# Gate projections by seven products in place of eight, beside attention, and a reordered entry to the experts

## The chip, the cores and the metric

The kernel runs on one core of a Trainium2 chip. The metric is the device time of one execution in microseconds (us). An execution of about 3.8 ms is compared with others by its median; differences under 0.2% (7.6 us) are not told apart.

## What is computed

Two transformer-like blocks over 1024 tokens of width 1024, in float32. The change touches two places. In the first block, each token is sent to two of 32 experts, whose rows are gathered in blocks of 128:

```python
buf = jnp.zeros((n_blocks * MOE_BLOCK, d), tok.dtype).at[dest].set(tok[token_of])
gate, up = jnp.split(xb @ e_w_in[e], 2, axis=-1)
return (jax.nn.silu(gate) * up) @ e_w_out[e]
```

In the second block, one projection of the normalised input gives the inputs of four mixers and, as its last 4096 columns, four gates per output column; the mixers, attention among them, do not need the gates, which weigh their outputs afterwards:

```python
u = h @ w_in[l]
c_q, c_kv, k_r, u_pool, z, xbc, dt, lru_g, lru_x, gates = jnp.split(u, pts, axis=-1)
y_a = mla_mixer(c_q, c_kv, k_r, cos, sin, ...)
gates = jax.nn.sigmoid(gates.reshape(b, s, N_BRANCH, D_MODEL))
merged = gates[:, :, 0] * (y_a @ w_branch[l, 0]) + ...
```

## The kernel before

Every float32 product is made of three matmuls (lines 100, 101, 102, `product3`): each operand is split into a rounded high part and a low remainder, and high x high, high x low and low x high are added in one PSUM bank. The rounding and the subtraction are instructions of their own.

**Bridge and experts.** The bridge (`Bridge`, trace names `br_`, `brl_`, `moe_`) ends the first block's mixer, writes the token rows to DRAM (`h2rows`), chooses the experts and works out for each token the slot in the sorted list. The first two blocks' lists are made on chip: VectorE marks which token stands in each slot (`mark`, `mark_next`, line 1946), TensorE turns the marks into indices (`listing`, line 1615), and GpSimd gathers the rows with an indirect DMA (line 1530). Then comes a barrier of all engines, and `experts` (trace names `ex_`). There GpSimd first scatters all token numbers to their slots in DRAM (`slots`, line 2126, 16 indirect DMAs), waits until they are there, and from then on loads each block's indices (line 2118) and gathers its rows (line 2121). ScalarE rounds the weights (line 2194), VectorE makes the remainders (line 2248); three raw buffers of 2 MB each hold gate, up and output weights in turn. TensorE works on block b in the order: transpose the rows of block b+1 (line 2145), up-projection of b, gate projection of b+1, output projection of b.

**Projection and attention.** `Projection` (object `F`, banks 5 to 7 of PSUM) makes 60 output tiles of 128 columns: 28 for the mixers, then 32 of gates. A tile is two units of 24 matmuls (8 blocks of the width, 3 matmuls each, 512 tokens). Weights arrive as 512 KB tiles on SyncE's queue; GpSimd rounds (line 2622) and subtracts (line 2624); ScalarE moves a finished unit out of PSUM (`take`, line 2671); SyncE stores the tile. The 28 mixer tiles are done just before `Attention` begins; all 32 gate tiles are made inside it, as filling: 9 units before the loop, then half units of 12 matmuls in the loop. The loop goes over 8 heads and 8 blocks b of 128 queries. In step n, by a written order, TensorE does: transposes of the probabilities of n (line 3262), scores of n+1 (line 3224), filling, probabilities times values of n (line 3272). Meanwhile VectorE takes the row maximum of the scores of n+1 (lines 3413 to 3420), ScalarE the exponentials (line 3324), and VectorE scales the output of n (`at_o`, line 3442). The filling covers this chain:

```python
self.fills = [2 - b % 2 for b in range(self.QB)]
F.halves(pe, self.fills[b])
```

At each head's last step the query of the next head (line 3205) and two more halves follow; in heads 1, 3, 5 and 7 also the transposes of the pair's outputs (line 3230), which need `at_o` of that step. Before the loop ScalarE waits for the state-space mixer's output to be stored, issues attention's loads, takes four units (line 2671) and then squares for the norms (line 3311).

Of the kernel before, what the change touches and what calls it, by code (L numbers as in the profile page):

```python
# [8 lines left out]
F32 = mybir.dt.float32  # L9
# [7 lines left out]
P = 128  # L17
D = 1024
# [1328 lines left out]
class Bridge:  # L1347
# [17 lines left out]
    def small(self, m):  # L1365
        self.idx, self.tok = m.sb("idx", [P, 2], I32), m.sb("tok", [P, NCX, 16], I32)
        self.owner, self.pairs = m.sb("owner", [P, NBLK + 2], I32), m.sb("pairs", [P, 1], I32)

    def keep(self, m):

        self.raw = [m.sb(f"raw{j}", [P, 4 * D]) for j in range(2)]
        self.rows_in = [m.sb(f"rows_in{j}", [P, D]) for j in range(2)]
        self.raw_in, self.x_in = m.sems("raw_in", 3), m.sems("x_in", 2)

    def room(self, s):
        self.row = [s.sb(f"row{j}", [P, D]) for j in range(2)]
# [13 lines left out]
        self.lt = s.sb("lt", [NG + NE, BANK])  # L1390
# [100 lines left out]
    def gpsimd(self, pool):  # L1491
# [36 lines left out]
        for b in range(2):  # L1528
            pool.wait_ge(self.idx_out, b + 1)
            G.indirect_dma_start(out=self.rows_in[b][:], out_offset=None, in_=self.R["h2rows"],  # L1530
                                 in_offset=bass.IndirectOffsetOnAxis(ap=self.idx[:, b:b + 1], axis=0)).then_inc(self.x_in[b], 16)

    def tensor(self, pe):
# [76 lines left out]
        def listing(b):  # L1610
# [3 lines left out]
            for c in range(NCX):  # L1614
                mm = T.matmul((self.banks[1], self.sm)[b][:, 0:1], self.marks[:, c, :], self.tokf[:, c:c + 1], start=c == 0, stop=c == NCX - 1)
# [38 lines left out]
        listing(1)  # L1654

    def scalar(self, act):
# [144 lines left out]
        for ch in range(4, NCX):  # L1801
            rows(ch)
        soft(1)

    def vector(self, dve):
# [127 lines left out]
        def mark():  # L1933
# [129 lines left out]
        mark_next()  # L2063
        soften(1)
        dve.wait_ge(self.listed, 2)
        V.tensor_copy(self.idx[:, 1:2], self.sm[:, 0:1]).then_inc(self.idx_out, 1)
        blocks()
        weigh(1)


def experts(nc, A, R, C, B):
# [3 lines left out]
    with Stage(nc, "ex") as s:  # L2075
        owner, pairs, raw_in, x_in = B.owner, B.pairs, B.raw_in, B.x_in
        raw = [*B.raw, s.sb("raw2", [P, U])]
        wh, wl = ({u: s.sb(f"{n}{u}", [P, U], F32R) for u in "guo"} for n in ("wh", "wl"))
# [6 lines left out]
        idx_in, scattered, stored = s.sem("idx_in"), s.sem("scattered"), s.sems("stored", 2)  # L2085
        (carried, rounded, left, used, turned, xh_done, xl_done, silu, hid_done, h_turned, hh_done, hl_done, taken) = (s.sem(n) for n in (
            "carried", "rounded", "left", "used", "turned", "xh_done", "xl_done", "silu", "hid_done", "h_turned", "hh_done", "hl_done", "taken"))
        turn = lambda t: t.rearrange("p (k t) -> p k t", t=P)
        half = lambda t, x: t[:, x * 2 * D:(x + 1) * 2 * D]
        with nc.Block() as block:  # L2090
# [24 lines left out]
            def _(pool):  # L2115
                def gather(b, j):
                    pool.wait_ge(carried, b - 1)
                    pool.dma_start(idx[j][:], R["slots"][bass.ds(b * SLOT, SLOT), :]).then_inc(idx_in, 16)
                    pool.wait_ge(idx_in, (b - 1) * 16)
# [4 lines left out]
                for c in range(NCX):  # L2124
                    for k in range(2):
# [2512 lines left out]
```

## Time and profile before

| | |
|---|---|
| runs | 3819.82, 3821.53, 3821.96 us; median 3821.53 us |
| profiled execution | 3822.48 us, span 3820.8 us, mean granted clock 0.956 |
| busy in the span | PE 3473.8 us (91%), PEld 2772.4 (73%), DVE 2424.8 (63%), ACT 1581.6 (41%), POOL 1121.3 (29%) |
| stages, us from the span's start | bridge from 684, experts 892 to 1631, join and mixers to 2140, attention 2140 to 2762, rest to 3821 |

PE is TensorE's matmuls, PEld its weight loads, DVE VectorE, ACT ScalarE, POOL GpSimd, SP SyncE. A matmul of 512 columns is pipelined: its duration in the rows is longer than the spacing from one start to the next.

### The profile page before, as it was taken

To read this page: it belongs to the slowest core of one execution; us is meant where nothing else is said; L and a number is where in the kernel's file an instruction comes from. 1 tells how busy PE (TensorE), PEld (TensorE's weight loads), DVE (VectorE), ACT (ScalarE), POOL (GpSimd) and SP (SyncE) were. 2 spreads that over 40 slices of the span, in tenths; PEclk is the share of its full clock that TensorE was granted. 3 is DMA by queue.
4 is the path that set the end of the run, shared out by engine and by line. 5 is a ranking of instruction groups with operands and counts; after the bars stand their busy time and mean duration, and the time that the engine had idled before them with its cause. 6 is when DMAs were issued, how large, how long until landed. Compare 5 with 4: busy or idle time off the path is not lost. (4 is left out here: it accounts for less than half of the span.)

```text
span 3820.8 us, 44308 instructions
## 1 busy us (share of the span) xinstructions
PE 3473.8 (91%) x16308; PEld 2772.4 (73%) x16308; DVE 2424.8 (63%) x2813; ACT 1581.6 (41%) x2197; POOL 1121.3 (29%) x675
## 2 busy tenths in 40 slices
PE   7899988595999999968989899999889889999997
PEld 3678777464888888846677667777777678878876
DVE  5569557646888888866656222222246488877778
ACT  4322234444777777734221222222232342234444
POOL 1232220135111111143331212222143455545442
PEclk9899999796999999989999999999999999999999
DMA  5312246646899999954421311111153524478854
GB/s 191 110 50 82 104 143 216 223 156 255 354 404 406 404 403 407 393 193 145 156 105 56 127 47 67 59 67 63 55 210 132 190 96 154 153 275 279 266 169 138
DMA packets 225015, 716.70 MB, mean 188 GB/s; under 512 B 26832, under 2 KB 61488, under 8 KB 208720
## 3 DMA queue, kind: packets, MB, share of 16 engines
q1 hardware_dynamic: 184000, 620.37, 44.6%
q10 hardware_dynamic: 31056, 64.28, 4.5%
q0 software_dynamic: 9792, 29.81, 2.0%
q8 instruction: 106, 1.74, 0.2%
q14 instruction: 61, 0.50, 0.0%
HBM read 573.48 MB, written 140.89 MB: 187 GB/s over the span
## 5 line engine op out<-in xcount | busy, mean ns | idle before, releaser
L100 PE MATMUL m_b<-b_high,m_high 128*128 128x512 f32 x960 | 403.5, 420 | 7.7 <-POOL m_low L2624 6.6
L102 PE MATMUL m_b<-b_high,m_low 128*128 128x512 f32 x960 | 377.0, 393 | 0.0
L101 PE MATMUL m_b<-b_rest,m_high 128*128 128x512 f32 x960 | 376.5, 392 | 0.0
L2622 POOL TENSOR_TENSOR m_high<-m_raw,m_one 128x1024 fp32r<-128x1024 f32 x60 | 119.7, 1995 | 759.8 <-PE m_b L102 681.8
L3918 POOL TENSOR_TENSOR t_wl<-t_buf,t_wh 128x512 fp32r<-128x512 f32 x136 | 194.9, 1438 | 240.7 <-ACT t_wh L4049 240.6
L100 PE MATMUL zs_z<-zs_hs,zs_high 128*128 128x512 f32 (+1 forms) x584 | 228.1, 391 | 8.8 <-DVE zs_hs L310 8.3
L2671 ACT ACTIVATE m_ob<-m_b 128x512 f32<-128x512 f32 x120 | 71.0, 596 | 374.3 <-PE m_b L102 338.2
L100 PE MATMUL t_b<-b_high,t_wh 128*128 128x512 f32 x544 | 215.1, 395 | 10.9 <-POOL t_wl L3918 10.9
L100 PEld LDWEIGHTS m_b<-b_high,m_high 128*128 128x128 f32 x960 | 182.2, 190 | 56.0 <-issue 10.2
L101 PE MATMUL zs_z<-zs_hs,zs_high 128*128 128x512 f32 (+1 forms) x584 | 220.3, 377 | 0.0
L102 PE MATMUL zs_z<-zs_hs,zs_low 128*128 128x512 f32 (+1 forms) x584 | 220.3, 377 | 0.0
L101 PEld LDWEIGHTS m_b<-b_rest,m_high 128*128 128x128 f32 x960 | 182.3, 190 | 45.0 <-issue 8.1
L101 PE MATMUL t_b<-b_rest,t_wh 128*128 128x512 f32 x544 | 213.2, 392 | 0.0
L102 PE MATMUL t_b<-b_high,t_wl 128*128 128x512 f32 x544 | 213.0, 391 | 0.0
L2248 DVE TENSOR_TENSOR ex_wlo<-moe_raw,ex_who 128x2048 fp32r<-128x2048 f32 x78 | 178.7, 2293 | 50.4 <-ACT ex_who L2194 49.7
L102 PEld LDWEIGHTS m_b<-b_high,m_low 128*128 128x128 f32 x960 | 181.6, 189 | 39.4
L2248 DVE TENSOR_TENSOR ex_wlg<-ex_raw,ex_whg 128x2048 fp32r<-128x2048 f32 x78 | 178.8, 2293 | 42.0 <-ACT ex_whg L2194 41.8
L4049 ACT ACTIVATE t_wh<-t_buf 128x512 fp32r<-128x512 f32 x136 | 85.8, 631 | 262.0 <-PE t_b L102 77.6
L2248 DVE TENSOR_TENSOR ex_wlu<-moe_raw,ex_whu 128x2048 fp32r<-128x2048 f32 x78 | 178.1, 2284 | 4.0 <-ACT ex_whu L2194 4.0
L428 POOL TENSOR_TENSOR zs_high<-zs_raw,zs_one 128x1024 fp32r<-128x1024 f32 x29 | 58.9, 2030 | 413.7 <-PE zs_z L102 408.5
L3442 DVE TENSOR_SCALAR at_o<-m_b,at_sm 128x64 f32<-128x64 f32 x64 | 18.2, 284 | 228.9 <-PE m_b L3272 201.8
L2194 ACT ACTIVATE ex_whu<-moe_raw 128x2048 fp32r<-128x2048 f32 x78 | 149.4, 1918 | 28.9 <-PE ex_pu L102 26.0
(707 smaller groups left out, 9467.7 us busy)
## 6 DMA issues: line engine op xcount, KB each, us to landing
moe_raw<-in_expert_w SPq DMA_DIRECT2D x79, 2048.0 KB, 10.2
ex_raw<-in_expert_w SPq DMA_DIRECT2D x39, 2048.0 KB, 10.5
t_raw<-in_w_ff SPq DMA_DIRECT2D x192, 256.0 KB, 3.6
m_raw<-in_w_ug SPq DMA_DIRECT2D x60, 512.0 KB, 4.4
t_buf<-hid SPq DMA_DIRECT2D x112, 256.0 KB, 4.4
hid<-t_x SPq DMA_DIRECT2D x96, 256.0 KB, 2.3
yrows<-ex_y ACTq DMA_DIRECT2D x38, 512.0 KB, 10.7
gates<-m_ob SPq DMA_DIRECT2D x32, 512.0 KB, 2.8
```

The lines of the kernel that those rows point to most:

```text
L100: nc.tensor.matmul(out, w[0], x[0], start=first, stop=False)
L101: nc.tensor.matmul(out, w[0], x[1], start=False, stop=False)
L102: return nc.tensor.matmul(out, w[1], x[0], start=False, stop=last)
L428: g.tensor_tensor(self.high[j][:], self.raw[j][:], self.one[:].broadcast_to([P, D]), ALU.mult).then_inc(self.rounded, 1)
L2194: S.activation(half(wh[u], x_), half(raw[slot], x_), ACT.Copy).then_inc(rounded, 1)
L2248: V.tensor_tensor(half(wl[u], x_), half(raw[slot], x_), half(wh[u], x_).bitcast(F32), ALU.subtract).then_inc(left, 1)
L2622: g.tensor_tensor(W.high[j][:], W.raw[j][:], W.one[:].broadcast_to([P, D]), ALU.mult).then_inc(W.rounded, 1)
L2671: self.nc.scalar.activation(self.ob[n % 2][:, c * BANK:(c + 1) * BANK], self.banks[m % len(self.banks)][:], ACT.Copy).then_inc(self.taken, 1)
L3442: V.tensor_scalar(self.o[p % 2][:, b, h % 2 * VH:(h % 2 + 1) * VH], ps[4][:, n % 2 * P:n % 2 * P + VH], sm[:, 1:2], None, ALU.mult).then_i ...
L3918: G.tensor_tensor(self.wl[:, f % 4], self.source(f), self.wh[:, f % 4].bitcast(F32), ALU.subtract).then_inc(self.split, 1)
L4049: S.activation(self.wh[:, f % 4], self.source(f), ACT.Copy).then_inc(self.rounded, 1)
```

## The change

**Gates.** A new class `Gates` (object `G`) makes the gates by Strassen's scheme. Weights (output half r, width half c) and input (width half, token half) are cut into 2 x 2 blocks; seven products instead of eight, each for 16 pairs of output tiles: 112 products of 12 matmuls, one kind after the other (ONE, TWO, SIX, SEVEN, FOUR, FIVE, THREE). `F` keeps only the 28 mixer tiles. Sums of weight blocks are made by GpSimd (up to two additions of 128x512 a product); one of them goes to DRAM and back (`gate_sum`). Partial sums go to DRAM and back (`gate_part`): SyncE loads them, VectorE adds PSUM to them, SyncE stores them or the finished gates. Sums of input blocks are made in place by VectorE in 16 pieces (`transform`), in heads 0 to 3 at b = 4 to 7. Product ONE is copied by ScalarE.

```diff
-        self.fills = [2 - b % 2 for b in range(self.QB)]
+        self.fills = [1 + (b in (4, 6)) for b in range(self.QB)]
+    PAIRS = 16
+    ONE, TWO, SIX, SEVEN, FOUR, FIVE, THREE = range(7)
+    WEIGHTS = (((0, 0, 1),), ((0, 1, 1),), ((1, 0, 1), (1, 1, 1), (0, 0, -1)), ((0, 0, 1), (1, 0, -1)), ((1, 1, 1),), ((1, 0, 1), (1, 1, 1)), ((0, 1, 1), (None, None, -1)))
+    FROM = ((None,), ("one",), ("one",), ("u2",), ("u3",), ("u3", "u2"), ("u4",))
+    INTO = (("one",), ((0, 0),), ("u2",), ("u3",), ((1, 0),), ((1, 1), "u4"), ((0, 1),))
+    RING, AHEAD, READ_AHEAD = 4, 3, 2
...
+    def step(self, sp, f):
+        self.keep_sum(sp, f + 1)
+        self.weights(sp, f + self.AHEAD)
+        self.read(sp, f + self.READ_AHEAD)
+        self.store(sp, f)
...
+    def halve(self, pool, f):
...
+        for i in range(1, len(terms)):
+            landed(i)
+            g.tensor_tensor(raw, raw, self.raw[at(i)], ALU.add if terms[i][2] > 0 else ALU.subtract).then_inc(self.summed, 1)
+            pool.wait_ge(self.summed, self.sums[f] - len(terms) + 1 + i)
+        if f >= self.RING:
+            pool.wait_ge(self.used, f - self.RING + 1)
...
+        g.tensor_tensor(self.wh[j], raw, W.one[:].broadcast_to([P, BANK]), ALU.mult).then_inc(self.rounded, 1)
+        pool.wait_ge(self.rounded, f + 1)
+        g.tensor_tensor(self.wl[j], raw, self.wh[j].bitcast(F32), ALU.subtract).then_inc(self.split, 1)
...
+    def multiply(self, pe, count):
+            pe.wait_ge(self.split, f + 1)
+            if f < 3:
+                pe.wait_ge(self.F.taken, 2 * N_U - 3 + f + 1)
+            elif f - 3 < self.PAIRS:
+                pe.wait_ge(self.copied, f - 3 + 1)
+            else:
+                pe.wait_ge(self.added, f - 3 - self.PAIRS + 1)
...
+    def add(self, dve, count):
+        for f in range(self.out, min(self.out + count, self.total)):
+            for slot, _, n in self.uses[f]:
+                dve.wait_ge(self.part_in[slot], 16 * (n + 1))
+            dve.wait_ge(self.used, f + 1)
+            for slot, _, _ in self.uses[f]:
+                ins = self.nc.vector.tensor_tensor(self.part[slot], self.part[slot], self.bank(f), ALU.subtract if x == self.FOUR else ALU.add)
...
+    def transform(self, dve):
+        st.then(V.tensor_tensor(y, terms[0][0], terms[1][0], ALU.add))
+        for b, sign in terms[2:]:
+            st.then(V.tensor_tensor(y, y, b, ALU.add if sign > 0 else ALU.subtract))
+        V.tensor_copy(high[k], y).then_inc(self.t_high, 1)
+        V.tensor_tensor(low[k], y, high[k].bitcast(F32), ALU.subtract).then_inc(self.t_low, 1)
...
     def tensor(self, pe):
-        F.multiply(pe, 4)
+        G.multiply(pe, 8)
-        F.multiply(pe, 3)
+        G.multiply(pe, 6)
-        F.multiply(pe, 1)
+        G.multiply(pe, 2)
-        F.multiply(pe, 1)
+        G.multiply(pe, 2)
-            F.halves(pe, self.fills[b])
+            G.multiply(pe, self.fills[b])
-                F.halves(pe, 2)
+                G.multiply(pe, 2)
     def scalar(self, act):
-        F.take(act, 4)
+        G.copy(act, 8)
-            take(self.fills[b])
-                take(2)
     def vector(self, dve):
             st.then(V.reciprocal(sm[:, 1:2], sm[:, 0:1]))
+            G.add(dve, self.fills[b])
+            if h < 4 and b >= 4:
+                G.transform(dve)
             dve.wait_ge(self.summed, n + 1)
+            if last:
+                G.add(dve, 2)
```

VectorE, attention, head 0, from the scaling of block 3's output to that of block 4 (`at_mx` row maximum, `at_sm` sums, `m_ob` partial sums, `b_high`/`b_rest` the input's halves, `at_t` the new sum); before:

```order
L3442 TENSOR_SCALAR at_o<-m_b,at_sm 128x64
L3413 TENSOR_TENSOR m_b<-m_b,all_cutq 128x128
L3417 TENSOR_REDUCE at_mx<-m_b 128x1
L3418 TENSOR_REDUCE at_mx<-m_b 128x1
L3419 TENSOR_TENSOR at_mx<-at_mx 128x1
L3420 TENSOR_SCALAR at_mx<-at_mx 128x1
L3436 TENSOR_TENSOR at_sm<-at_sm 128x1
L3437 RECIPROCAL at_sm<-at_sm 128x1
L3442 TENSOR_SCALAR at_o<-m_b,at_sm 128x64
```

and, between the last two of these, now:

```order
L2899 TENSOR_TENSOR m_ob<-m_ob,m_b 128x512 x2
L2917 TENSOR_TENSOR at_t<-b_high,b_rest 128x512
L2919 TENSOR_TENSOR at_t<-at_t,b_high 128x512
L2919 TENSOR_TENSOR at_t<-at_t,b_rest 128x512
L2919 TENSOR_TENSOR at_t<-at_t,b_high 128x512
L2919 TENSOR_TENSOR at_t<-at_t,b_rest 128x512
L2921 CAST b_high<-at_t 128x512
L2923 TENSOR_TENSOR b_rest<-at_t,b_high 128x512
L3680 TENSOR_SCALAR at_o<-m_b,at_sm 128x64
```

Two additions and one piece of seven operations stand ahead of `at_o`, and so ahead of the next row maximum.

**Entry to the experts.** A third list is made in the bridge (`mark_next(2)`, `listing(2)`), so block 2's rows are gathered from an index on chip. Of the 16 scatters four are issued in the bridge, behind the two gathers. ScalarE rounds the first gate and up weights in the bridge, ahead of its last softmax, into memory shared with the bridge's weights; VectorE's `blocks` moves ahead of the second index.

```diff
+            self.scatter(b)
+        act.wait_ge(self.used, self.NU)
+        for j, u in enumerate("gu"):
+            act.wait_ge(self.raw_in[j], 16)
+                S.activation(high[u][:, cut], self.raw[j][:, cut], ACT.Copy).then_inc(self.e_rounded, 1)
         soft(1)
...
-        mark_next()
+        mark_next(1)
         soften(1)
+        mark_next(2)
+        blocks()
         dve.wait_ge(self.listed, 2)
         V.tensor_copy(self.idx[:, 1:2], self.sm[:, 0:1]).then_inc(self.idx_out, 1)
-        blocks()
         weigh(1)
+        dve.wait_ge(self.listed, 3)
+        V.tensor_copy(self.idx[:, 2:3], self.lb[:, 0:1]).then_inc(self.idx_out, 1)
...
-                for x_ in range(2):
-                    high("g", 0, 0, x_)
                 rows_high(0, 0)
-                for x_ in range(2):
-                    high("u", 1, 0, x_)
```

GpSimd from the bridge's gathers to the first blocks of the experts (`moe_rows_in` rows, `moe_idx` index on chip, `ex_idx` index from DRAM; the branch is the stage's barrier); before:

```order
L2114 UNCONDITIONAL_BRANCH
L2126 DMA slots<-moe_tok,all_dest 6400x16 x16
L2129 TENSOR_TENSOR ex_carry<-all_ones 128x1
L2118 DMA ex_idx<-slots 128x16
L2121 DMA moe_rows_in<-h2rows,ex_idx 128x1024
```

and now:

```order
L1544 DMA moe_rows_in<-h2rows,moe_idx 128x1024
L1381 DMA slots<-moe_tok,all_dest 6400x16 x2
L1544 DMA moe_rows_in<-h2rows,moe_idx 128x1024
L1381 DMA slots<-moe_tok,all_dest 6400x16 x2
L2142 UNCONDITIONAL_BRANCH
L1381 DMA slots<-moe_tok,all_dest 6400x16 x2
L2157 DMA moe_rows_in<-h2rows,moe_idx 128x1024
L1381 DMA slots<-moe_tok,all_dest 6400x16 x10
L2160 TENSOR_TENSOR ex_carry<-all_ones 128x1
L2146 DMA ex_idx<-slots 128x16
L2149 DMA moe_rows_in<-h2rows,ex_idx 128x1024
```

Block 2's gather now stands behind two scatters of the stage and not behind all sixteen; the first that needs the list in DRAM is block 3.

## Rows read from the trace of the kernel before

**Rows 1.** Windows: stage, busy time of each engine (instructions), granted clock, DMA share, GB/s.

```profile
core 0: us, PE busy (x) PEld busy (x) DVE busy (x) ACT busy (x) POOL busy (x), PEclk, DMA share, GB/s
952.00:1631.00 679.00, 667.57 (x3106) 543.78 (x3104) 588.77 (x333) 528.06 (x371) 89.19 (x109) 1.00 0.97 391
...
2236.00:2762.00 526.00, 511.83 (x2531) 401.91 (x2529) 131.63 (x442) 141.78 (x353) 110.83 (x52) 1.00 0.17 60
```

**Rows 2.** Timeline of PE, experts, rows of block 2: start, length, [idle before <-releaser].

```profile
951.27 1.97 PE L2145 MATMUL ex_px<-all_ident,moe_rows_in 128*128 128x128 f32 x8 [16.26 <-DMA moe_rows_in<-h2rows,ex_idx]
```

**Rows 3.** Timeline of POOL, entry to the experts.

```profile
893.50 1.01 POOL L2126 DMA_INDIRECT slots<-moe_tok,all_dest  x1 [6.61 <-POOLq L48]
...
924.43 2.49 POOL L2126 DMA_INDIRECT slots<-moe_tok,all_dest  x1 [0.30 <-issue]
...
935.22 0.59 POOL L2118 DMA_DIRECT2D ex_idx<-slots  x1 [0.84 <-POOL ex_carry L2129]
...
943.25 1.02 POOL L2121 DMA_INDIRECT moe_rows_in<-h2rows,ex_idx  x1 [0.15 <-POOL ex_carry L2120]
```

**Rows 4.** Timeline of ACT, end of the bridge and first rounding of the experts.

```profile
882.03 0.22 ACT L1724 ACTIVATE br_e<-br_e 128x20 f32<-128x20 f32 x1 [7.96 <-DVE br_e L1922]
893.06 3.71 ACT L2194 ACTIVATE ex_whg<-moe_raw 128x2048 fp32r<-128x2048 f32 x2 [10.80 <-PEq L48]
```

**Rows 5.** Timeline of PE, filling in attention, starts twelve matmuls apart.

```profile
2244.39 0.39 PE L100 MATMUL m_b<-b_high,m_high 128*128 128x512 f32 x1
...
2247.11 0.39 PE L100 MATMUL m_b<-b_high,m_high 128*128 128x512 f32 x1
```

**Rows 6.** Waits of the loop, 2236 to 2762: total us, times, longest.

```profile
PE m_b L3262 <- ACT at_pr L3324: 12.0, 8, 2.2
```

**Rows 7.** Timeline of ACT, SP and POOL, start of attention.

```profile
2157.74 1.09 ACT L2671 ACTIVATE m_ob<-m_b 128x512 f32<-128x512 f32 x2 [12.74 <-issue]
...
2168.68 1.15 ACT L3311 ACTIVATE at_pT<-at_cq 128x512 f32<-128x512 f32 x2 [1.93 <-DMA at_pT<-in_w_uv]
...
2144.53 1.89 POOL L2622 TENSOR_TENSOR m_high<-m_raw,m_one 128x1024 fp32r<-128x1024 f32 x1 [20.26 <-PE m_b L102]
...
2158.85 0.32 SPq L2677 DMA_DIRECT2D gates<-m_ob  x1
2159.22 0.43 SPq L2611 DMA_DIRECT2D m_raw<-in_w_ug  x1
...
2169.27 1.89 POOL L2622 TENSOR_TENSOR m_high<-m_raw,m_one 128x1024 fp32r<-128x1024 f32 x1 [9.48 <-DMA m_raw<-in_w_ug]
```

**Rows 8.** Timeline of PE and ACT, head 0, blocks 4 to 6.

```profile
2271.70 1.22 PE L3272 MATMUL m_b<-at_v,at_pT 128*128 128x64 f32 x10
...
2274.63 0.69 PE L100 MATMUL m_b<-b_high,m_high 128*128 128x512 f32 x1
...
2278.97 0.93 PE L3262 MATMUL m_b<-all_ident,at_pr 128*128 128x128 f32 x7
...
2278.17 0.20 ACT L3324 ACTIVATION_READ_ACCUMULATOR at_pr<-m_b,at_mx 128x1 f32 x1
```

**Rows 9.** Timeline of DVE, an addition of 128x512, both operands in SBUF.

```profile
2085.63 0.69 DVE L3012 TENSOR_TENSOR sdb_S<-sdb_S,sd_tot 128x512 f32<-128x512 f32 x1
```

**Rows 10.** Timeline of DVE and POOL in the last stage, operations that meet.

```profile
3205.56 1.67 DVE L4298 TENSOR_TENSOR t_x<-t_x,t_buf 128x512 f32<-128x512 f32 x1
...
3205.01 1.68 POOL L3918 TENSOR_TENSOR t_wl<-t_buf,t_wh 128x512 fp32r<-128x512 f32 x1 [3.76 <-ACT t_wh L4049]
```

**Rows 11.** Groups of POOL, 2236 to 2762: busy us, mean ns | idle before.

```profile
L2624 POOL TENSOR_TENSOR m_low<-m_raw,m_high 128x1024 fp32r<-128x1024 f32 x26 | 61.6, 2369 | 2.0
L2622 POOL TENSOR_TENSOR m_high<-m_raw,m_one 128x1024 fp32r<-128x1024 f32 x26 | 49.2, 1894 | 377.6 <-PE m_b L102 377.6
```

**Rows 12.** DMA issues of the page: KB each, us from issue to landing.

```profile
t_buf<-hid SPq DMA_DIRECT2D x112, 256.0 KB, 4.4
...
yrows<-ex_y ACTq DMA_DIRECT2D x38, 512.0 KB, 10.7
```

More of the change, by code:

```diff
@@ L1375, in room, with expert_halves @@
+    def expert_halves(self):
+        high, low = (t[:].rearrange("p k t -> p (k t)") for t in (self.mixh, self.mixl))
+        return ({u: t[:, x * 4 * D:(x + 1) * 4 * D] for x, u in enumerate("gu")} for t in (high, low))
     def room(self, s):
-        self.row = [s.sb(f"row{j}", [P, D]) for j in range(2)]
-        self.L, self.em, self.top = s.sb("L", [P, NCX, NG + NE]), s.sb("em", [P, NCX, NE]), s.sb("top", [P, NCX, 8])
+        room, by_expert = self.late_rows, lambda x: x.rearrange("p (c e) -> p c e", e=NE)
+        self.row, self.shift, self.lt = [room[:, 0:D], room[:, D:2 * D]], room[:, 2 * D:3 * D], room[0:NG + NE, 3 * D:3 * D + BANK]
+        self.em, self.both = by_expert(room[:, 3 * D + BANK:3 * D + BANK + NCX * NE]), by_expert(room[:, 4 * D - NCX * NE:4 * D])
+        self.top = s.sb("top", [P, NCX, 8])
@@ L3283, in tensor @@
                     score(n + 1)
-        F.settle()
+        G.multiply(pe, G.total)
     def scalar(self, act):
-        S, ps, F = self.nc.scalar, self.ps, self.F
+        S, ps, F, G = self.nc.scalar, self.ps, self.F, self.gates
         for e in self.earlier:
@@ L3314, in scalar @@
             S.activation(self.rs[w][:], self.rs[w][:], ACT.Sqrt).then_inc(self.rooted, 1)
-        F.take(act, 3)
+        G.copy(act, 6)
         for c in range(self.QB):
@@ L3335, in pair @@
             act.dma_start(self.R["y"][p], self.yT[:]).then_inc(self.stored, 16)
[L3337 removed]
+        G.copy(act, 2)
         weigh(0)
         weights(1)
[L3340 to L3346 removed]
         for n in range(MH * self.QB):
@@ L3479, in _ @@
                 lru.constants(sp)
-                for n in range(N_UG):
+                for n in range(N_U):
                     if n >= 2:
@@ L3489, in _ @@
                     ssd.load(sp, n)
-                for n in range(N_UG - 2, N_UG):
+                    if n == N_U - 2:
+                        for f in range(G.AHEAD):
+                            G.weights(sp, f)
+                for n in range(N_U - 2, N_U):
                     F.landed(sp, n)
+                for f in range(G.total):
+                    G.step(sp, f)
+                G.over(sp)
                 att.over(sp)
@@ L3497, in _ @@
                 join.gpsimd(pool_, lambda n: F.halve(pool_, n))
-                for n in range(2, N_UG):
+                for n in range(2, N_U):
                     F.halve(pool_, n)
+                for f in range(G.total):
+                    G.halve(pool_, f)
             @block.tensor
```

245 lines of the change are left out of this document (200 added, 45 removed).

## The prediction

> **What bounds the kernel now.** I read the windows by stage first. In the experts PE and the DMA engines are both full (667.57 of 679 us, DMA 0.97); in attention only PE is (511.83 of 526 us, DMA 0.17) [rows 1]. So in both places time comes only out of PE's work or PE's waits. Then PE's timeline at each place. In the experts one idle stretch stands out, 16.26 us until the rows of block 2 have landed [rows 2]; GpSimd's timeline shows why: 16 scatters from 893.50 to 926.9, their landing, an index load from 935.22, a gather from 943.25 [rows 3]. In attention PE waits for the softmax only once a head, 8 times, 12.0 us in all [rows 6]; everything else is hidden by the filling. Twelve matmuls of filling take 2.72 us (2247.11 less 2244.39), 0.2267 us each [rows 5].
>
> **The change part by part.**
>
> *Products.* Before, 64 gate units of 24 matmuls, 1536; now 112 products of 12, 1344. Ahead of the loop the count is the same (9 units, 18 products), so the 192 go out of the loop, where PE is the bound: 192 x 0.2267 = **43.5 us less**, if the thinner filling still covers the softmax. Most steps now have 12 matmuls instead of alternately 24 and 12. The steps that had 12 already show what is left over: the scores of block 6 were begun before 2274.63, the exponentials were read at 2278.37, PE came for them at 2278.97 [rows 8]: 0.60 us of slack. At smaller b the row maximum and the exponentials are shorter, so I take no loss there; two fillings at b = 4 and 6 leave 2.7 us more. ScalarE's unit moves leave the loop; it was not waited for, so nothing.
>
> *Additions of partial sums on VectorE.* One of 128x512 per product, 0.69 us [rows 9], two in FIVE. It starts when the filling ends; PE then does the value matmuls, transposes and scores before the next row maximum can begin, 2.93 us at b = 4 (2271.70 to 2274.63) [rows 8] and about 1 us at b = 0. An addition and `at_o` take about 1.0 us: zero, covered by these.
>
> *Pieces of input sums.* Sixteen, in heads 0 to 3, b = 4 to 7. With waits 0.72 us an operation (0.69 plus issue) [rows 9]: 7 operations, 5.0 us, in head 0; 5 operations, 3.6 us, in heads 1 to 3. At b = 4 the next maximum waits for 0.7 (addition), the piece T and 0.3 (`at_o`), against 2.93 us of PE work and 0.60 of slack: PE loses T - 2.5. That is 2.5 + 3 x 1.1 = 5.8 us; with about 1 us at the last step of heads 1 and 3, where the pair's transposes wait for `at_o`, **8 us** at the least. But GpSimd halves weights at the same time. Where an operation of VectorE with both inputs in SBUF meets one of GpSimd, one waits for the other: 1.67 and 1.68 us [rows 10], where an addition alone is 0.69 [rows 9]. If each piece meets three to four GpSimd operations at about 1 us, T is 8.5 and 7.1 us: b = 4 costs 6.0 + 3 x 4.6 = 20, b = 5 (two fillings follow, T - 6) 2.5 + 3 x 1.1 = 6, the last steps of heads 1 and 3 about 4 each: **34 us**. GpSimd is busy less than half the time with kinds of two operations, more with SIX: I take **20**, in the middle.
>
> *GpSimd and SyncE as feeders.* Halves of 128x512 cost half of 1894 and 2369 ns [rows 11]: 2.1 us for kinds of one block. A sum costs one more subtraction's price, 1.2: SIX 4.5, SEVEN, FIVE, THREE 3.3. PE takes a product every 5 us on average ((526 - 43.5) / 94 in the loop), every 3.5 to 4.5 at b = 0 to 3. Only SIX is near. There SyncE, in one order, keeps the sum, waits for it to land, loads three blocks, reads and stores; a landing is 4.4 us at most by the nearest row [rows 12]. Bounds: nothing (three products of lead), or 16 products at 0.75, 12 us. I take **3**.
>
> *Start of attention.* PE leaves the last mixer unit at 2144.5, ScalarE comes to the first copy at 2157.74, and squares begin at 2168.68 when the loads are in [rows 7]. Three PSUM banks held three units (16.4 us); now three products, 8.2 us, so PE stands from 2152.7 to 2158.4. The other five products need 13.6 us and a copy 0.6: squares at 2172.6, 4 us late at the least. SyncE loads products 4 to 7 only as copies are stored, among ScalarE's loads: a store at 2158.85 and a load at 2159.22, 1 MB together, took until 2169.27 [rows 7]. If the weights of product 7 land at 2174, then 2.1 to halve, 2.7 to multiply, 0.6 to copy: 11 us late. All that follows hangs on the squares. I take **8**, nearer the row. The Trainium skill (DMA: Bandwidth & Descriptors, Queues, rings and completion order) says that a DMA engine takes turns between the queues packet by packet; by that SyncE's queue would have half of the engines, at half of the 391 GB/s of [rows 1] I estimate 1 MB in 5.4 us, not 10.4, the start 6 us late and the total 2 us lower. The row decides.
>
> *Entry to the experts.* Block 2's gather stands behind two scatters: 16.3 us of waiting go [rows 2]. ScalarE's rounding, 3.71 us for each of two weights, goes into its 7.96 us of idling ahead of the softmax [rows 4]: covered, and worth half of the gate's rounding, 2 us, at the first product. The two scatters behind the second gather, 2.06 us each ((924.43 - 893.50) / 15), make GpSimd the last at the barrier; it was idle 6.61 us there [rows 3]: 0 to 4 us, I take 1.5. Next late: block 3's rows. Thirteen indirect DMAs from 895 end at 922; landing and carry as before 8.7 us (926.5 to 935.22), index 8.0, gather 8.0 [rows 2, 3]: 946.6. Block 2 would begin at 951.3 - 17 + 18.4 = 952.7 (679 us hold 37 of the 38 blocks [rows 1, 12]). So it is in time by 6 us: **17 us less**, bounds 9 (if it is not) and 19.
>
> *Sum.* -43.5 - 17 + 20 + 3 + 8 = -29.5. The profiled execution took 3822.5 us, 1.0 above the median of 3821.5: 3793 in its own time, **3792 us** against the median. With every bound at its good end -50.5 (3771), at its bad end +4.5 (3826).
>
> **The rivals.**
>
> *The input sums are hidden.* VectorE and GpSimd seldom meet: 8 instead of 20 and no loss in feeding: 3777. For it: GpSimd idles 377.6 us before its rounding in the loop [rows 11]. Against: its new work is released by the same end of filling as the piece. Chance 0.20.
>
> *The feed is the new bound.* GpSimd and SyncE lag in SIX (12 instead of 3) and the start costs 11 instead of 8, with a few us in the two-block kinds: 3807. For it: 4.5 us against 3.5 to 4.5 at small b. Against: lead of three products. Chance 0.20.
>
> *Block 3's rows become the wait.* 8 us of the 17 come back: 3800. The margin is 6 us on four chained landings. Chance 0.10.
>
> *The thin cover breaks: slower.* VectorE waits in order for each partial sum's landing, and the next row maximum stands behind it. If a sum's store, landing and read (4.4 us each [rows 12]) come late in most of the 40 steps with one filling (five a head), each costs the lateness less 0.60. Beyond 29.5 / 40 = 0.74 us a step over the slack the gain is gone; at 1.5 us a step, 60 us: 3852. For it: no slack above 0.60 was seen at b = 5. Against: the read is issued two products ahead, about 10 us, and DMA share is 0.17 [rows 1]. Chance 0.10.
>
> **How the numbers follow.** The forecast has 0.40. No change is within 7.6 us (0.2%, about what a measurement of this kernel can tell). Faster: 0.37 of the forecast, 0.20, 0.14 of the feed, 0.09 of block 3: 0.80. Same: 0.03, 0.05 and 0.01: 0.09. Slower: the thin cover 0.10 and 0.01 of the feed: 0.11. The range, 3772 to 3817, reaches from the good end of the bounds to a little past the feed's case; it leaves out the thin cover and the worst end.
>
> **What would show it.** Right: 1344 gate matmuls; PE's wait for block 2's rows gone, block 2's start near 952; squares near 2168 + 8 less the earlier shift; idle of PE before the transposes (`at_pr`) grown in heads 0 to 3, at b = 4 above all, and not in heads 4 to 7. Wrong: waits of VectorE for `gate_part` landings, of PE for the halves of SIX over 12 us, idle of PE in heads 4 to 7, or a new wait for rows at block 3.

## The result and the profile after

| | median, us | runs | lowest to highest |
|---|---|---|---|
| before | 3821.7 | 4 | 3819.8 to 3826.0 |
| after | 3848.1 | 4 | 3844.3 to 3853.1 |

The ratio is 1.0067, with a 95% interval of 1.0053 to 1.0081: 26 us slower, where 30 us faster were forecast, and 31 us above the range's upper end. The two profiled executions (spans 3820.8 and 3845.5 us), cut at the same places:

| stretch of the span, us | before | after | difference | forecast |
|---|---|---|---|---|
| to the end of the experts | 1630.6 | 1613.5 | -17.1 | -17 |
| mixers, to attention's first instruction | 522.9 | 518.3 | -4.6 | 0 |
| entry of attention, to the first transposes of the loop | 88.2 | 103.8 | +15.6 | +8 |
| loop, to the last value matmul | 517.0 | 544.8 | +27.8 | -20.5 |
| all behind it, to the last work of an engine | 1058.2 | 1061.3 | +3.0 | 0 |

The second row is no effect of the change: over the kernels of this study this stretch took 518.0 to 523.0 us, also where nothing in it differed. Nor is the first row good to the tenth: in the thirteen kernels that share the new entry that stretch ended between 1607.6 and 1615.9 us, a spread that is mostly there when the experts begin (891.0 to 898.0 us). The loss lies in two places, the entry of attention and the loop.

The windows of the changed kernel that answer to [rows 1] (stretch, busy time of each engine, granted clock, DMA share, GB/s): the experts, the loop, then heads 1, 2 and 4. The first window begins 8 us behind block 2's rows (935.97), so its length is not to be set against that of [rows 1].

```profile
core 0: us, PE busy (x) PEld busy (x) DVE busy (x) ACT busy (x) POOL busy (x), PEclk, DMA share, GB/s
944.00:1613.50 669.50, 658.51 (x3072) 535.80 (x3070) 585.72 (x332) 523.38 (x369) 83.75 (x107) 1.00 0.99 400
2235.00:2781.00 546.00, 490.25 (x2315) 374.32 (x2316) 308.61 (x640) 108.16 (x294) 324.81 (x264) 0.96 0.62 203
...
2301.00:2383.00 82.00, 68.79 (x306) 50.55 (x307) 50.48 (x91) 14.31 (x40) 52.30 (x42) 0.94 0.68 221
2383.00:2471.00 88.00, 67.62 (x290) 50.06 (x289) 47.15 (x87) 13.18 (x36) 59.39 (x47) 0.88 0.59 189
...
2543.00:2602.00 59.00, 57.70 (x288) 45.25 (x288) 27.45 (x67) 13.01 (x36) 27.73 (x24) 1.00 0.51 164
```

Head 4 is what was forecast for all heads: 59.1 us where 64.5 stood, 5.4 less, and 24 matmuls at 0.2267 us are 5.44. Heads 1 and 2 took 81.5 and 88.1. Against a clean head (59.1, and 63.4 where the pair's work follows) the eight heads are 6.5, 18.1, 29.0, 8.8, 0, 0.7, 6.6 and 1.7 us late, 71.4 in all; less the 43.5 of the products that is 27.9, the loop's loss to 0.1 us. Products of kind SIX (32 to 47) run from head 1's third step into head 2's fifth.

The waits of the changed kernel in the loop: total us, times, longest. SyncE's queue (SPq) is shown for heads 1 and 2 alone.

```profile
PE m_b L100 <- POOL m_low L2854: 30.6, 15, 5.1
PE m_b L3506 <- ACT at_pr L3568: 18.0, 13, 2.2
...
DVE at_kr L2899 <- DMA at_kr<-gate_part: 15.0, 4, 4.6
...
DVE m_ob L2899 <- DMA m_ob<-gate_part: 11.6, 5, 4.5
...
SPq L2780 <- DMA gate_sum<-at_graw: 39.3, 8, 5.7
SPq L2780 <- DMA gate_sum<-m_raw: 36.4, 8, 5.3
```

Before, PE waited for the softmax, 12.0 us [rows 6], and next to nothing else (0.5 us). Now its waits are some 56 us, most of them for GpSimd's halves, and behind those stands SyncE: 16 times, once in each SIX product, it waits for the landing of the sum that it has just stored, 75.7 us together, 4.7 on average and 5.7 at the longest. SyncE's issues in head 2 (start, length):

```profile
2386.80 0.43 SPq L2797 DMA_DIRECT2D gate_sum<-m_raw  x1
2392.62 0.81 SPq L2790 DMA_DIRECT2D m_raw<-in_w_ug  x2
2393.47 0.43 SPq L2790 DMA_DIRECT2D at_graw<-in_w_ug  x1
2394.00 0.38 SPq L2811 DMA_DIRECT2D m_ob<-gate_part  x1
2394.42 0.43 SPq L2824 DMA_DIRECT2D gate_part<-m_ob  x1
2394.90 0.43 SPq L2797 DMA_DIRECT2D gate_sum<-at_graw  x1
2400.38 0.33 SPq L2790 DMA_DIRECT2D at_graw<-in_w_ug  x1
```

A sum is stored at 2386.80, the next loads go out at 2392.62; three loads, a read and a store follow, and behind these on the same queue the next sum, at 2394.90, which is landed by 2400.38, when the next load goes out. From the first such store (2310.05) to the sixteenth (2425.36) the period is 7.7 us, where the steps want a product every 4.9 (59.1 / 12).

PE in the same place (start, length, idle before), and windows of 4 us with the granted clock. The first matmul of a product comes 2.95 us late, the next ones follow 0.43 us apart, where 0.23 stood in [rows 5]: PE had been busy for 1.05 of the 4 us before, the granted clock was at its lower level, 0.50, and the product took 5.1 us instead of 2.7.

```profile
2386.43 0.79 PE L100 MATMUL m_b<-b_high,m_high 128*128 128x512 f32 x1 [2.95 <-POOL m_low L2854]
2387.02 0.63 PE L101 MATMUL m_b<-b_rest,m_high 128*128 128x512 f32 x1
2387.45 0.63 PE L102 MATMUL m_b<-b_high,m_low 128*128 128x512 f32 x1
```

```profile
2383.00:2387.00 4.00, 1.05 (x4) 0.58 (x3) 1.55 (x5) 0.84 (x3) 3.22 (x3) 0.68 0.61 174
2387.00:2391.00 4.00, 4.00 (x11) 3.10 (x10) 0.00 (x0) 0.00 (x0) 1.51 (x2) 0.50 0.82 289
```

Over the loop this is about a third of the loss. The windows of the eight heads before, summed:

```profile
sum 518.00, PE 507.24 PEld 398.30 DVE 130.75 ACT 139.02 POOL 110.83; mean PE 63.40 PEld 49.79 DVE 16.34 ACT 17.38 POOL 13.85
```

PE was busy 507.24 us; without the products' 43.5 that is 463.7, and 490.25 were measured: 26.5 of the 71.4 us are the same matmuls taking longer. Before, every head's granted clock was 1.00. Now it is 0.95, 0.94, 0.88 and 0.95 in heads 0 to 3 and 0.97 in head 6, which by these windows' lengths is worth up to 24 us. So most of the 26.5 us is the clock; the rest is not taken apart.

The pieces of input sums, head 0, fifth step: timelines of VectorE, GpSimd and PE.

```profile
2261.03 0.68 DVE L2917 TENSOR_TENSOR at_t<-b_high,b_rest 128x512 f32<-128x512 f32 x1
...
2263.92 1.67 DVE L2919 TENSOR_TENSOR at_t<-at_t,b_high 128x512 f32<-128x512 f32 x1
...
2269.08 0.28 DVE L3680 TENSOR_SCALAR at_o<-m_b,at_sm 128x64 f32<-128x64 f32 x1
...
2263.41 1.62 POOL L2854 TENSOR_TENSOR m_low<-m_raw,m_high 128x512 fp32r<-128x512 f32 x1
...
2269.50 2.79 PE L3516 MATMUL m_b<-at_v,at_pT 128*128 128x64 f32 x12 [3.20 <-DVE at_o L3680]
```

The piece takes 8.1 us (2261.03 to 2269.08) where its operations meet GpSimd's, as in [rows 10]; the next one, which meets none, takes 4.7. The Trainium skill (SBUF — State Buffer, SBUF: two separate sides) says that of an operation of VectorE with two inputs in SBUF and a GpSimd operation that reads SBUF the one that starts first holds a shared pair of ports for the whole instruction, and the other waits. The trace agrees: 1.67 and 1.62 us side by side, 0.68 alone for VectorE's.

The entry of attention, which answers to [rows 7]: SyncE, GpSimd, ScalarE.

```profile
2124.44 0.33 SPq L2706 DMA_DIRECT2D u<-m_ob  x1
2131.69 0.33 SPq L2790 DMA_DIRECT2D m_raw<-in_w_ug  x1
...
2137.51 0.45 SPq L2790 DMA_DIRECT2D at_graw<-in_w_ug  x1
...
2145.93 1.04 POOL L2852 TENSOR_TENSOR m_high<-at_graw,m_one 128x512 fp32r<-128x512 f32 x1 [8.80 <-DMA at_graw<-in_w_ug]
...
2153.31 0.60 ACT L2888 ACTIVATE m_ob<-m_b 128x512 f32<-128x512 f32 x1 [10.13 <-PE m_b L102]
...
2161.99 1.14 ACT L3555 ACTIVATE at_pT<-at_cq 128x512 f32<-128x512 f32 x2
```

SyncE awaits the last `u` block before it loads product 3, and loads product 4 only behind its first store: those weights, issued at 2137.51, are there at 2145.93. The squares come 30.1 us behind attention's first instruction, 15.2 before.

The entry to the experts, which answers to [rows 2, 3]: GpSimd, and PE at block 3.

```profile
901.70 3.05 POOL L2157 DMA_INDIRECT moe_rows_in<-h2rows,moe_idx  x1 [0.30 <-issue]
...
937.97 1.01 POOL L2149 DMA_INDIRECT moe_rows_in<-h2rows,ex_idx  x1
...
954.17 1.03 PE L2179 MATMUL ex_px<-all_ident,moe_rows_in 128*128 128x128 f32 x8
```

Block 2's gather goes out at 901.70 instead of 943.25, block 3's at 937.97, and PE takes block 3's rows at 954.17 without a wait.

### The profile page after: what moved, and what is told of

It reads as the page before. It is cut to its first block and busy times, and to the rows that moved or that the text cites. A ratio compares the mean times of both kernels' runs of the same rounds, so it can differ in the third digit from the quotient of the medians.

```text
span 3845.5 us, 45170 instructions
## 1 busy us (share of the span) xinstructions
PE 3465.5 (90%) x16132; PEld 2755.0 (72%) x16132; DVE 2603.9 (68%) x3018; ACT 1554.6 (40%) x2149; POOL 1356.7 (35%) x913
## 5 line engine op out<-in xcount | busy, mean ns | idle before, releaser
L100 PE MATMUL m_b<-b_high,m_high 128*128 128x512 f32 x896 | 384.7, 429 | 54.3 <-POOL m_low L2854 42.7
L101 PE MATMUL m_b<-b_rest,m_high 128*128 128x512 f32 x896 | 357.7, 399 | 0.0
L102 PE MATMUL m_b<-b_high,m_low 128*128 128x512 f32 x896 | 357.5, 399 | 0.0
L2278 DVE TENSOR_TENSOR moe_mixl<-moe_late_rows,moe_mixh 128x2048 fp32r<-128x2048 f32 x78 | 178.7, 2292 | 42.3 <-ACT moe_mixh L2228 42.3
L102 PEld LDWEIGHTS m_b<-b_high,m_low 128*128 128x128 f32 x896 | 173.3, 193 | 38.7
L2278 DVE TENSOR_TENSOR moe_mixl<-moe_raw,moe_mixh 128x2048 fp32r<-128x2048 f32 x80 | 182.4, 2282 | 5.3 <-PEq L48 5.3
L2652 POOL TENSOR_TENSOR m_high<-m_raw,m_one 128x1024 fp32r<-128x1024 f32 x28 | 60.2, 2150 | 286.7 <-PE m_b L102 218.6
L2228 ACT ACTIVATE ex_who<-moe_raw 128x2048 fp32r<-128x2048 f32 x78 | 149.1, 1913 | 24.5 <-DMA moe_raw<-in_expert_w 20.5
L2228 ACT ACTIVATE moe_mixh<-moe_raw 128x2048 fp32r<-128x2048 f32 x76 | 145.7, 1919 | 25.6 <-PE ex_pu L102 24.2
L3568 ACT ACTIVATE at_pr<-m_b,at_mx 128x512 f32<-128x512 f32 (+2 forms) x96 | 55.2, 578 | 244.8 <-DVE at_mx L3654 244.8
```

The costliest lines, as they stand in the source:

```text
L100: nc.tensor.matmul(out, w[0], x[0], start=first, stop=False)
L101: nc.tensor.matmul(out, w[0], x[1], start=False, stop=False)
L102: return nc.tensor.matmul(out, w[1], x[0], start=False, stop=last)
L2228: S.activation(half(wh[u], x_), half(raw[slot], x_), ACT.Copy).then_inc(rounded, 1)
L2278: V.tensor_tensor(half(wl[u], x_), half(raw[slot], x_), half(wh[u], x_).bitcast(F32), ALU.subtract).then_inc(left, 1)
L2652: g.tensor_tensor(W.high[j][:], W.raw[j][:], W.one[:].broadcast_to([P, D]), ALU.mult).then_inc(W.rounded, 1)
```

## The experiments

e3 and e4 leave out the sums of the input blocks; all others compute the whole result. The experiments ran in four groups (e1 to e4, e5 to e8, e9 to e11, e12), each on its own chip and with the kernel before beside it (medians 3819.8, 3824.2, 3822.2 and 3821.9), so groups are compared by ratios. "Entry" and "loop" are the stretches of the table above in the profiled execution.

| run | median, us | ratio to before, 95% | entry | loop |
|---|---|---|---|---|
| after | 3848.1 | 1.0067 (1.0053 to 1.0081) | 103.8 | 544.8 |
| e1 entry to the experts alone | 3802.7 | 0.9953 (0.9936 to 0.9969) | 88.2 | 517.0 |
| e2 no store wait | 3827.6 | 1.0018 (1.0009 to 1.0028) | 103.5 | 527.3 |
| e3 no input sums | 3831.2 | 1.0022 (1.0012 to 1.0031) | 103.4 | 527.9 |
| e4 neither | 3799.4 | 0.9946 (0.9929 to 0.9962) | 103.2 | 496.3 |
| e5 weights early | 3845.7 | 1.0060 (1.0042 to 1.0079) | 95.9 | 542.8 |
| e6 = e2, sums moved | 3818.0 | 0.9987 (0.9977 to 0.9996) | 103.2 | 514.2 |
| e7 = e6 + e5 | 3810.1 | 0.9963 (0.9953 to 0.9973) | 96.0 | 520.2 |
| e8 = e7, four ahead | 3824.1 | 1.0001 (0.9989 to 1.0013) | 96.2 | 528.6 |
| e9 = e2, sums spread | 3806.9 | 0.9958 (0.9945 to 0.9971) | 103.5 | 510.1 |
| e10 = e9 + e5, copies early | 3806.1 | 0.9956 (0.9943 to 0.9969) | 99.7 | 508.9 |
| e11 = e10, four ahead in SIX | 3798.3 | 0.9932 (0.9919 to 0.9945) | 99.4 | 496.6 |
| e12 = e11, three pieces at entry | 3788.5 | 0.9912 (0.9899 to 0.9926) | 93.6 | 498.0 |

**e1. The entry to the experts alone.** The change's first ten hunks (Bridge and experts) on the kernel before; the gate projections stay as they were.

> The kernel before with only the reworked entry to the experts; the gate products stay as they were. Theory (the changed kernel's experts end 17.0 us earlier and nothing behind them needs that time): 3821.7 - 17 = 3804.7 us, between 3802 and 3808. Rival (the 17 us are given back at the start of attention, which waits for transfers): 3812 to 3822 us. So the seven products would cost the changed kernel 3848.1 - 3804.7 = 43 us by the theory, 26 to 36 by the rival.

Measured 3802.7: 17.1 us less than before, entry and loop as before to 0.1 us. That is in the theory's range: nothing of the 17 us is given back (by the interval of the ratio it is 12 to 24 us), and the seven products cost the changed kernel some 44 us (1.0067 less 0.9953, of 3822).

**e2. No wait for the kept sum.**

```diff
-                    *(q.sb(f"graw{j}", [P, BANK])[:] for j in range(2))]
+                    *(q.sb(f"graw{j}", [P, BANK])[:] for j in range(2)), attention.rope.sin[:, lo], attention.rope.sin[:, hi]]
...
+            elif x == self.SIX:
+                among = (0, 4, 6) if i == 0 else (1, 2, 3, 5, 7)
+            else:
+                among = range(8)
+            slot = min(among, key=lambda a: (last.get(a, -1), a))
```

> The changed kernel with eight tiles of raw weights instead of six from kind SIX on, three of them for the sums that are kept: the load of product f+3 then overwrites the sum of product f and not that of f+1, whose store SyncE has just issued. Theory A (SyncE waits 5.3 to 5.7 us in each SIX product for the landing of its own store, behind its own loads; period 7.65 us): the period falls to what GpSimd needs, two sums of 1.34, one rounding of 1.08 and one remainder of 1.36 us, 5.1 to 5.5 us; about 28 us less, 3820 us (3812 to 3828), SyncE's wait for the store under 20 us in all. Rival B (VectorE's input sums hold the products of these heads too): 3843 to 3850 us. Rival C (the three loads and the stores themselves take over 7 us a product): 3835 to 3848 us, with the waits of GpSimd for landings as long as now (55 us in this stretch).

**e3. No input sums.** The calls of `G.transform` and PE's waits on `t_low` go.

> The changed kernel without the sixteen pieces of input sums on VectorE; left out are the sums of the input blocks, so the four kinds SIX, SEVEN, FOUR and FIVE multiply the unsummed blocks. Theory A (the pieces cost only where they stand ahead of a row maximum, 5 to 9 us a head in heads 0 and 3, while heads 1 and 2 stay bound by the feed): 15 to 19 us less, 3829 to 3833 us. Rival B (they are the main cost): 30 us less or more, 3818 us or lower. Rival (nothing waits for them): 3845 to 3850.

**e4. Both.**

> Both edits together: eight tiles of raw weights from kind SIX on, and no input sums on VectorE (left out: the sums of the input blocks). The excess of heads 0 to 3 over head 4 is 6.5, 18.2, 29.0 and 8.9 us, 62.6 us together. Theory A with the pieces: all of it but about 8 us goes (GpSimd still needs 5.4 us for a SIX product where the steps give 4.9): 3794 us (3786 to 3802), the heads 0 to 3 at 59 to 64 us each. Rival D (a thin cover costs in each head whatever the feed): over 3810 us.

By their ratios, e2 to e4 are 19, 17 and 46 us below the changed kernel. All three lie in theory A's ranges; in e2 the 19 stand against 28 expected. Waits of SyncE in heads 1 and 2 of e2, and of PE in the loop of e3:

```profile
SPq L2846 <- DVE m_ob L2922: 58.4, 10, 13.3
SPq L2846 <- DVE at_kr L2922: 11.6, 4, 8.2
SPq L2819 <- POOL m_sin L2869: 10.2, 4, 3.2
```

```profile
PE m_b L100 <- POOL m_low L2854: 37.3, 17, 5.4
```

In e2 the wait for the store's landing is gone; SyncE now waits for VectorE's additions and GpSimd's sums. Head 2 falls from 88.1 to 70.5 us, but head 1 only from 81.5 to 80.2. In e3, heads 0 and 3 are near clean (59.1 and 65.7), while heads 1 and 2 stay at 82.8 and 83.0, held by the feed. In e4 heads 1 and 2 take 68.5 and 64.7. Their windows in e2, then in e4:

```profile
2299.00:2379.00 80.00, 68.52 (x305) 50.93 (x305) 54.46 (x91) 14.28 (x38) 62.76 (x48) 0.91 0.71 241
2379.00:2449.50 70.50, 60.54 (x288) 46.25 (x288) 44.55 (x87) 13.19 (x36) 49.95 (x40) 0.98 0.66 219
...
2294.00:2362.00 68.00, 64.21 (x304) 48.49 (x303) 31.18 (x70) 13.93 (x37) 58.12 (x48) 0.97 0.85 284
2362.00:2427.00 65.00, 60.10 (x288) 46.31 (x288) 27.11 (x68) 13.32 (x38) 48.03 (x40) 0.97 0.70 238
```

The mean period from the first stored sum to the sixteenth tells the feed from the rest: 7.7 us in the changed kernel and 7.7 in e3, without any input sums; 6.4 in e2 and 5.6 in e4, without the wait. So with the wait in place it sets the period, with the input sums or without. Together the two edits save 10 us more than one by one (14 in the loops of the profiled executions; by the intervals of the ratios the 10 alone are not clear of noise): in head 1 above all either cause fills the time that the other leaves. e2's edit also gives the later kinds eight tiles; heads 3 to 7 took the same within 1.6 us, so that is not what was gained. Rivals B and C fall. So does D in the large: in e4 heads 0 and 4 take 59.1 us, with the same cover. But 22.8 us of lateness stay in e4, 5.1 and 5.6 in heads 1 and 2, some 10 in heads 5 to 7.

**e5. The weights early.**

```diff
+                for f in range(G.AHEAD, 6):
+                    G.weights(sp, f)
+                for f in range(G.total):
+                    G.step(sp, f)
                 for n in range(N_U - 2, N_U):
                     F.landed(sp, n)
-                for f in range(G.total):
-                    G.step(sp, f)
```

> The changed kernel with SyncE's weights for products 3 to 5 issued behind those of 0 to 2, ahead of the last u stores' landing (which it now awaits at the stage's end), and from there five products ahead through kinds ONE and TWO. Theory: the late squares (14.9 us later behind the stage's entry than before) come from weights that SyncE issues only after a 7 us wait and behind its first store, so that TensorE stands 5.3 and 5.9 us before products 4 and later: about 11 us less, 3837 us (3833 to 3841), the squares 16 to 20 us behind the stage's entry where 29.9 stand now. Rival: ScalarE's eight copies ahead of the squares set the time: under 3 us less, 3845 us or more. Rival: the weights then share the way with attention's own loads, which land later: 3842 to 3848 us.

By the median the rival came out: 3845.7, not told from the changed kernel. In the trace the entry is 7.9 us shorter and the squares come 22.8 us behind the first instruction: between theory and rival. About half of the 15.6 us lost there was the late weights; PE then waited 5.5 us for ScalarE's first copy.

**e6. Sums moved, e7 with the early weights, e8 with four products ahead.** In e6, ahead of the last step's `greatest(n + 1)`:

```diff
-            if h < 4 and b >= 4:
+            if (h, b) in ((0, 5), (1, 5)) or h < 4 and b >= 6 or h == 4 and b == 7:
                 G.transform(dve)
...
+                if h < 5:
+                    G.transform(dve)
                 greatest(n + 1)
```

> Eight tiles of raw weights as in the run without the store wait, and the sixteen pieces of input sums moved: in place of those of the fifth and sixth step of a head, one behind the last step's normalisation, while TensorE makes two products (heads 0 to 4), so that two stay at a sixth step (heads 0 and 1). The whole result is computed. Theory (a piece costs only where a row maximum stands behind it and the next probabilities wait): of the 28.2 us between the runs with and without the sums (3827.6 and 3799.4) all but 3 to 8 us goes: 3805 us (3801 to 3810). Rival (a piece costs in any place, since it slows GpSimd and the sums that take products out of PSUM): at most half goes, 3813 to 3820 us.

> The two edits together, the whole result computed: sums moved with eight tiles, and the early weights. If the terms add: 3805 - 11 = 3794 us (3788 to 3802). Rival (what is gained at the start is lost in the first head, which then waits for the feed): as without the early weights, 3802 to 3810 us.

> As the run with both edits, and from kind SIX on SyncE issues the loads four products ahead instead of three, four tiles for the kept sums and four for the other terms, and the read of a partial sum ahead of the loads. Theory (what is left in heads 1 and 2 without sums and store wait, 5.1 and 5.6 us, is GpSimd waiting for loads that SyncE issues only behind the store of the product three before): 5 to 10 us less than without, 3787 us (3782 to 3791). Rival (GpSimd's 5.4 us a SIX product against some 4.9 that the steps give, a rate and no lateness): within 3 us of it, 3791 to 3797 us.

e6 came out at the rival's 3818, not at 3805. The trace shows where: the eighth step, which now held two pieces, took 22.4 us instead of 17.8 in head 0 and 29.2 instead of 22.1 in head 1. e7 missed too: by the medians it gained 7.9 us on e6, but from the higher level, and in its profiled execution the loop gave back 6.0 of the 7.2 us that the entry gained. e8 missed by 37 us. In its own place the theory held (third steps of heads 1 and 2: 4.6 and 4.5 us, 5.3 and 9.0 in e7), but the eighth steps grew again, to 25.5 us in head 0, and head 6, kind FIVE, from 69.9 to 76.1, where VectorE waited 26.0 us for partial sums instead of 15.8. e8 has the reads ahead of the loads, as well as the longer lead and a fourth tile for kept sums; no run takes these apart.

**e9. Sums spread, e10 with early weights and copies, e11 with four ahead in kind SIX alone.**

```diff
+        for _ in range(4):
+            G.transform(dve)
         for w, width in enumerate((QL, KVL)):
...
-            if h < 4 and b >= 4:
+            if h < 5 and b >= 6 or h in (2, 3) and b == 5:
                 G.transform(dve)
```

```diff
+        G.copy(act, 3)
         for dst, src in ((self.cq[:], self.R["u"][U_CQ:U_CQ + 3].rearrange("n p t -> p n t")),
...
-        G.copy(act, 8)
+        G.copy(act, 5)
```

> Eight tiles of raw weights as in the run without the store wait; the four pieces for kind SIX are made at the entry to attention, where VectorE waits over 20 us for the first means, and of the other twelve no step has two: they stand at the seventh and eighth step of heads 0 to 4, and at the sixth of heads 2 and 3. The whole result is computed. Theory (a piece is free where VectorE has room for it, and what the moved sums still cost was two pieces in one eighth step: +4.6, +7.1, +2.6, +1.8 us in heads 0, 1, 2, 4): 2 to 5 us above the run with neither (3799.4), 3803 us (3799 to 3808). Rival (a piece costs some 0.8 us wherever it stands, by slowing GpSimd): 3810 to 3816 us.

> The same, with the weights early as in the run of that name, and ScalarE's first three copies ahead of the eight transfers that it issues, 4.3 us of them, where they stood behind. Theory (the late squares are the sum of both: the weights 7.4 us by the trace, the copies about 4): 8 to 12 us less than without, 3794 us (3788 to 3800); the squares 17 to 20 us behind the stage's entry. Rival (attention's own loads, issued 1.6 us later, then set the squares): squares 22 us or more behind the entry, 3797 to 3803 us.

> The same again, and within kind SIX alone the loads issued four products ahead. Theory (in the run with four products ahead the steps of heads 1 and 2 were clean, 4.6 and 4.5 us at the third step against 5.3 and 9.0, and the loss lay in the other heads): 2 to 5 us less than without, 3790 us (3786 to 3796). Rival (GpSimd's rate in kind SIX, whatever the lead): within 2 us of the run without.

e9 is within the theory's range: head 0 is clean, and what is left of the pieces is head 1's eighth step (28.5 us instead of 22.1) and some 4 us in each of heads 2 and 3. e10 missed: the squares came 21.6 us behind the entry, but the root behind them waited for VectorE, which was still at the four pieces (34 us, most additions 1.4 to 1.65 us). One wait of ScalarE there in e10:

```profile
ACT at_pr L3584 <- DVE at_pr L3637: 5.9, 1, 5.9
```

e11 gained 7.9 us over e10, more than the 2 to 5 expected, and at 3798.3 still missed its range, since it started from e10. The third steps of heads 1 and 2 fell from 8.3 and 9.7 to 4.6 us, and PE's waits for halves in these heads from 5.8 to 1.0 us. GpSimd's work is the same, so the lateness in kind SIX that e4 still had was not its rate, but loads that came too late; whether the lead, the fourth tile or the read's new place did more is not shown.

**e12. Three pieces at the entry, the fourth behind the keys.**

```diff
-        for _ in range(4):
+        for _ in range(3):
             G.transform(dve)
...
         rotate_keys()
+        dve.wait_ge(self.rotated, 2)
+        G.transform(dve)
         query(0)
```

> The last kernel (sums spread, weights and copies early, four products ahead in kind SIX) with three pieces of the sums for SIX at the entry to attention and the fourth behind the rotation of the keys, where VectorE then stands 12.6 us until the first queries. The whole result is computed. Theory (four pieces in a row take 35 to 45 us there, 1.4 to 1.65 us an addition beside GpSimd's halving, and so hold the first means back by about 6 us): from the stage's entry to the first step 92 to 95 us where 99.2 stood, and 5 us less in all, 3793 us (3788 to 3799). Rival (the first means wait for TensorE's eight products in any case): 98 us or more, 3797 to 3802 us.

As the theory said: entry 93.6 us, and 3788.5 in all, 33 us under the kernel before and some 60 under the changed one. It beats both, and e1 too (the intervals do not meet); against e11 the intervals overlap, and what speaks for it is the shorter entry in the trace (93.6 after 99.4). Its windows of heads 1 and 2:

```profile
2282.00:2350.00 68.00, 62.82 (x304) 47.60 (x304) 45.56 (x81) 14.14 (x38) 60.96 (x49) 1.00 0.83 284
2350.00:2414.00 64.00, 60.39 (x288) 46.26 (x288) 40.24 (x83) 13.17 (x36) 47.41 (x39) 0.97 0.66 229
```

68 and 64 us where 82 and 88 stood, PE's busy time 6 to 7 us shorter for the same matmuls, at a granted clock of 1.00 and 0.97.

## Why the prediction was wrong

- *Products, -43.5: right.* Head 4 shows it to 0.1 us, and so do heads 0 of e4 and e9: where neither feed nor sums were late, the thin cover lost nothing.
- *Entry to the experts, -17: right*, in the trace and in e1 (that it agrees to 0.1 us is luck, with a spread of 8 us in where the experts end); block 3's rows were in time, so that rival falls.
- *Feeders, +3, at most 12: this step failed.* It gave the wait for the kept sum "three products of lead", or at the worst 0.75 us a product. But a SIX product takes three raw tiles of six, so the load for product f + 3 overwrites the sum of f + 1, which SyncE stored one instruction earlier. The wait has no lead at all and sets the period itself: 4.7 us of waiting and 3.0 of issues and sums. At 7.7 us instead of 4.9, 16 products are 45 us; heads 1 and 2 lost 47 with the sums and 43 without them (e3). Taking the wait away was worth 19 us alone and 31.8 without the sums (3831.2 to 3799.4); the later loads of the same kind cost a further 8 (e11). GpSimd's own work, forecast at 4.5, is 2 x 1.28 + 1.04 + 1.28 = 4.9 us (e4), just what the steps want. The rival on the feed had the place, not the size.
- *The landing, "4.4 us at most by the nearest row": misread and too low.* The 4.4 of [rows 12] is a median and no upper bound, and of a load. The sixteen stores of sums took 4.0 to 6.7 us from issue to landing, 5.4 in the median. They stood behind three loads, a read and a store on their own queue; in e2, without the wait, the median is 3.6, and no run shows what makes the difference.
- *Pieces of input sums, +20: mechanism and size right.* The first took 8.1 us where 8.5 was reckoned, the loss lay at b = 4 and 5 of heads 0 and 3 and not at b = 6 and 7. The last step of head 1 lost 4.7 us by e2, as forecast, that of head 3 nothing. All sixteen were 17 us beside the bad feed and 28.2 without it (3827.6 to 3799.4), within the bounds of 8 and 34.
- *Start of attention, +8, at most 11: 15.6.* The bound had one slow load, product 7's, and that one product ahead of the squares. But product 4's weights, issued behind SyncE's first store and so behind ScalarE's first copy (2136.52), were there at 2145.93; product 4 was copied at 2153.31, and products 5 to 7 followed one by one, 2.7 us apart. With the weights issued early the entry took 7.9 us less (e5), and PE waited 5.5 us there for ScalarE's first copy.
- *The granted clock stood in no term.* The same matmuls took 26.5 us longer over the loop, 23 of them in heads 0 to 3, where PE waited; most of that is the clock.
- *The thin cover, slower, 3852:* the time came near by luck, the mechanism was another. VectorE waited for partial sums nine times in all, 26.6 us, not in forty steps, and 19.6 of them in heads 1 and 2, where SyncE was late with everything.

The two terms that missed did so to the same side: -29.5 forecast, +26 measured. The loop's share of that is 48 us, the entry's 8.

Open: the 9 to 12 us that heads 5 to 7 lose in most versions (15 in e7, 20 in e8), and what one piece costs in head 1's eighth step; no run took either apart. The 3.0 us behind the loop are not a cost that stays: e12 took 1056.8 us there, before 1058.2.

## What to carry to other kernels

Before a ring gets the credit of its lead, write down for one turn which earlier instruction each reuse waits on: a tile that is stored and then reloaded by the same in-order queue has a lead only if another turn's store lies between. A wait that sets a period costs its whole length times the turns, not what is left over. And where the bound engine idles, look at the granted clock too: here 45 us of added waiting came with 26.5 us of slower matmuls, while the 12.0 us of short waits before (2.2 at the longest) came with a clock of 1.00.

## What the runs showed that I had not expected

- Behind a wait of 2.95 us (at 2386.43) PE's granted clock was at its lower level for the next product: matmuls 0.43 us apart instead of 0.23. It was not so behind every wait: behind one of 2.40 us (at 2409.88) the clock of the 4 us windows stayed at 1.00.
- A 256 KB store behind three loads, a read and a store of 256 KB on one queue landed 4.0 to 6.7 us behind its issue, 5.4 in the median; the profile's median for the loads of raw weights, of the same size, is 4.1.
- In 34 us of VectorE's pieces beside GpSimd's halving (e10) most additions took 1.4 to 1.7 us, twice their 0.69 and more.
- Two causes in the same heads were worth 10 us more together than one by one (14 in the loops of the traces), so each undone alone looks smaller than it is.
